# A hybrid decoder layer on eight cores: depthwise-convolution taps on TensorE for two channel chunks only, early taps on VectorE, and the LayerNorm's inverse deviation by Ln and Exp

### Which function is being tuned?

```python
def hybrid_layer(x, ...):
    x = x + 0.5 * swiglu(rmsnorm(x, g1), w1g, w1u, w1d)
    h = rmsnorm(x, gm)
    z = h @ w_in + b_in
    u = z[..., :C] * sigmoid(z[..., C:2*C])              # C = 512: 4 chunks of 128 channels
    p_in = z[..., 2*C:]
    u_ext = concatenate([conv_prev, u], axis=1)          # 30 positions of history
    c = depthwise_causal_conv(u_ext, w_dw, b_dw)         # 31 taps per channel
    c = silu(layernorm(c, ln_g, ln_b))                   # over the 512 channels
    q = multiscale_pool(concatenate([pool_prev, p_in], axis=1), ...)
    x = x + concatenate([c, q], -1) @ w_out + b_out
    return x + 0.5 * swiglu(rmsnorm(x, g2), w2g, w2u, w2d)
```

### Which lines change?

TensorE's taps: `PEK` gives 0 or 8 taps by group and chunk, and only chunks 2 and 3 of group 1 have 8; one weight load of diagonals instead of two. Chunks 0 and 1 accumulate their first 10 taps (`KH`) in a buffer of their own, so that they can start during the input projection; the tap after these writes the sum to its old place. The new tokens' products with their history move to the down projection of FFN 1 of group 0, and the products among the new tokens themselves become 16 small instructions. `Sqrt` and VectorE's reciprocal become `Ln` and `Exp(-0.5 x)` on ScalarE. The statistics of group 1's three tiles move from behind the third, fourth and fifth block to behind the fifth, sixth and seventh (`LN_AT`), and the steps behind them move too.

```diff
-CV = (0, 2)
-LN_AT = (4, 2)
+PEK = ((0, 0, 0, 0), (0, 0, 8, 8))
+KH = 10
+LN_AT = (4, 4)
 def cv_seq(G):
-    return [("c", G, c, t) for c in range(4) for t in range(len(TILES[G]))] if CV[G] else []
+    return [("c", G, c, t) for c in range(4) if PEK[G][c] for t in range(len(TILES[G]))]
...
# TensorE, conv(G)
-                for c in range(4):
-                    for t, (c0, N) in enumerate(TILES[G]):
+                for x in cv_seq(G):
...
-                        for k in range(4 * CV[G]):
+                    for k in range(PEK[G][c]):
...
# ScalarE
             def ln_std(G, t):
-                e.activation(out=ln_rstd[:, 0:N], in_=ln_rstd[:, 0:N], func=AF.Sqrt).then_inc(a_std.s, 1)
+                e.activation(out=ln_rstd[:, 0:N], in_=ln_rstd[:, 0:N], func=AF.Ln).then_inc(a_ln.s, 1)
+                e.wait_ge(a_ln.s, a_ln.at((G, t)))
+                e.activation(out=ln_rstd[:, 0:N], in_=ln_rstd[:, 0:N], func=AF.Exp, scale=-0.5).then_inc(a_std.s, 1)
             def ln_second(i):
-                if i == 1:
+                if i == 3:
                     ln_copies(1, 0)
-                elif i == 2:
+                elif i == 4:
                     ln_mean(1, 0)
                     ln_copies(1, 1)
                     ln_std(1, 0)
-                elif i == 3:
+                elif i == 5:
                     ln_mean(1, 1)
                     ln_copies(1, 2)
                     ln_std(1, 1)
-                elif i == 4:
+                elif i == 6:
                     ln_out(1, 0)
-                elif i == 5:
                     ln_mean(1, 2)
+                elif i == 7:
                     ln_std(1, 2)
                     ln_out(1, 1)
-                elif i == 7:
-                    ln_out(1, 2)
...
                 if i == 0:
                     store_y(BLOCKS[0][-1])
+                    ln_out(1, 2)
                 deviation(("out", b))
# VectorE
-                    acc = c32[G][:, c, 0:Np]
+                    early = c < 2 and k < KH
+                    acc = head[c][:, 0:Np] if early else c32[G][:, c, 0:Np]
+                    was = head[c][:, 0:Np] if c < 2 and k <= KH else acc
...
-            def ln_inverse(G, t):
+            def ln_prod(G, t):
                 e.wait_ge(a_std.s, a_std.at((G, t)))
-                e.reciprocal(out=ln_rstd[:, 0:N], in_=ln_rstd[:, 0:N]).then_inc(v_ln.s, 1)
-                e.wait_ge(v_ln.s, v_ln.at((G, t, 1)))
                 e.tensor_tensor(out=ln_mr[:, 0:N], in0=psg[t % 2][:, 0:N], in1=ln_rstd[:, 0:N], op=ALU.mult).then_inc(v_ln.s, 1)
...
             def beside_second(n):
-                if n < 4:
-                    conv(3 - n % 2 if n < 3 else len(pending["conv"]))
-                elif n == 6:
+                if n < 7:
+                    conv(3 - n % 2 if n < 6 else len(pending["conv"]))
+                elif n == 10:
                     ln_var(1, 0)
-                elif n == 7:
-                    ln_inverse(1, 0)
-                elif n == 8:
+                elif n == 11:
+                    ln_prod(1, 0)
                     ln_scale(1, 0)
-                elif n == 9:
+                elif n == 12:
+                    ln_shift(1, 0)
                     ln_var(1, 1)
-                    ln_shift(1, 0)
-                elif n == 10:
-                    ln_inverse(1, 1)
-                elif n == 11:
+                elif n == 13:
+                    ln_prod(1, 1)
                     ln_scale(1, 1)
-                elif n == 12:
+                elif n == 14:
+                    ln_shift(1, 1)
                     ln_var(1, 2)
-                    ln_shift(1, 1)
-                elif n == 13:
-                    ln_inverse(1, 2)
-                elif n == 14:
+                elif n == 15:
+                    ln_prod(1, 2)
                     ln_scale(1, 2)
-                elif n == 15:
-                    ln_shift(1, 2)
...
# down_phase, out_phase
+                    if (f, G) == (0, 0) and n % 4 == 2:
+                        sample_history(n // 4)
...
+                    if G == 0 and i < 7:
+                        conv(1)
                     if i:
                         normalise(("out", b - 1))
                     elif G == 1:
                         finish(("d2", b - 1))
+                        ln_shift(1, 2)
# around the input projections
                     z(0, c, t)
+                    if c >= 2:
+                        conv(2)
+            conv(2 * KH - 8)
+            conv(2)
...
                     z(1, c, t)
-            for c in range(4):
-                sample_conv(c)
+                    if c >= 2:
+                        conv(1)
+            for m in (3, 2, 1):
+                sample_new(m)
+            conv(2 * KH - 6)
...
-            conv(8)
+            sample_new(0)
...
-                    conv(3 if i >= 42 else 2)
+                    conv(3 if i % 4 == 0 else 2)
```

More of the change, by code:

```diff
@@ L167 @@
 WEIGHTS = ([("gu", 0, 0, j) for j in ALLJ] + [("wd", 0, 0, k) for k in range(DSL)]
-           + [("gu", 0, 1, 0)] + [("win", 0, c) for c in range(6)] + [("dg", 0, i) for i in range(CV[0])]
+           + [("gu", 0, 1, 0)] + [("win", 0, c) for c in range(6)]
            + [("gu", 0, 1, j) for j in ALLJ[1:]] + [("wd", 0, 1, k) for k in range(DSL)]
-           + [("win", 1, c) for c in range(6)] + [("dg", 1, i) for i in range(CV[1])] + [("wout", 0, k) for k in range(OSL)] + [("gu", 1, 0, j) for j in ALLJ] + [("wd", 1, 0, k) for k in range(DSL)]
+           + [("win", 1, c) for c in range(6)] + [("dg", 1, 0) for _ in cv_seq(1)[:1]] + [("wout", 0, k) for k in range(OSL)] + [("gu", 1, 0, j) for j in ALLJ] + [("wd", 1, 0, k) for k in range(DSL)]
            + [("gu", 1, 1, j) for j in ALLJ] + [("wd", 1, 1, k) for k in range(DSL)])
@@ L221, in build_program @@
     wout = din("wout", (OSL, 128, WSLOT))
-    wdiag = din("wdiag", (max(CV), 128, WSLOT))
+    wdiag = din("wdiag", (1, 128, WSLOT)) if cv_seq(1) else None
     wpool = din("wpool", (128, 4 * 128))
@@ L294, in build_program @@
         sums_t = [h32[:, o + i * HMAX:o + (i + 1) * HMAX] for i in range(2)]
-        sprod = h32[:, o:o + NSS * DSEQ * CONV_W].rearrange("p (s i k) -> p s i k", i=DSEQ, k=CONV_W)
+        sprod = qbuf[:, :, :].rearrange("p g n -> p (g n)").bitcast(F32)[:, 0:NSS * DSEQ * CONV_W].rearrange("p (s i k) -> p s i k", i=DSEQ, k=CONV_W)
+        head = [h32[:, HMAX // 2 + c * NP[1]:HMAX // 2 + (c + 1) * NP[1]] for c in range(2)]
+        assert HMAX // 2 + 2 * NP[1] <= 8 * HMAX // 2
         o += 2 * HMAX
@@ L299, in build_program @@
         o += 2 * NPS
-        sacc = h32[:, o:o + 4 * ST].rearrange("p (c n) -> p c n", n=ST)
-        assert o + 4 * ST <= JC * HMAX // 2
+        assert o <= JC * HMAX // 2
+        sacc = usext[:, :, :, :].rearrange("p c s n -> p (c s n)").bitcast(F32).rearrange("p (c n) -> p c n", c=4)[:, :, 0:ST]
         psext = psx[:, :, PX:].rearrange("p g (s n) -> p g s n", n=PH + DSEQ)
@@ L396, in build_program @@
         a_mean = sig("a_mean", ln_tiles)
+        a_ln = sig("a_ln", ln_tiles)
         a_std = sig("a_std", ln_tiles)
@@ L410, in build_program @@
         scaled = gb1
-        conv_order = [(G, c, k) for G in range(2) for p in (0, 2) for k in range(4 * CV[G], CONV_W) for c in (p, p + 1)]
+        conv_order = [(G, c, k) for G in range(2) for p in (0, 2) for k in range(PEK[G][p], CONV_W) for c in (p, p + 1)]
         v_cv = sig("v_cv", conv_order)
@@ L415, in build_program @@
         v_sum = sig("v_sum", [(G, g, k) for G in range(2) for g in range(4) for k in (("p", "s") if G else ("p",))])
-        v_sc = sig("v_sc", [(c, i) for c in range(4) for i in range(2)])
+        v_sc = sig("v_sc", [(c, i) for c in range(4) for i in range(3)])
+        v_sn = sig("v_sn", [(m, c) for m in (3, 2, 1) for c in range(4)])
         v_ut = sig("v_ut", range(4))
@@ L419, in build_program @@
         v_dd = sig("v_dd", [(G, g) for G in range(2) for g in range(4)])
-        v_ln = sig("v_ln", [(G, t, i) for G, t in ln_tiles for i in range(5)])
+        v_ln = sig("v_ln", [(G, t, i) for G, t in ln_tiles for i in range(4)])
         def weight_landed(n):
@@ L491, in unit @@
                     if u in AFTER_LN[g]:
-                        e.wait_ge(v_ln.s, v_ln.at((g, len(TILES[g]) - 1, 2)))
+                        e.wait_ge(v_ln.s, v_ln.at((g, len(TILES[g]) - 1, 1)))
                 free_g, free_u = free_pair(u)
@@ L542, in conv @@
                 n0 = WNO["dg", G, 0]
-                for i in range(CV[G]):
-                    e.wait_ge(*weight_landed(n0 + i))
+                e.wait_ge(*weight_landed(n0))
                 e.wait_ge(v_un.s, v_un.at(("z", G, 3, len(TILES[G]) - 1)))
-                if G == 1:
-                    e.wait_ge(v_hist.s, v_hist.at(3))
-                for c in range(4):
-                    for t, (c0, N) in enumerate(TILES[G]):
[L550 to L553, removed]
-                        for k in range(4 * CV[G]):
```

(112 more changed lines are left out.)

### Where does the old version spend its time?

One profiled execution on the slowest core, in us unless ns is written; L12 is line 12 of the kernel. 1 busy time (PEld: TensorE's weight loads), 2 busy tenths in 40 slices (PEclk: granted clock), 3 DMA queues, 4 the chain that ended last, 5 costly groups with the idle time before them and its releaser, 6 DMA issues.

```text
span 1184.2 us, 18827 instructions; the slowest of 8 cores (1180.1 to 1184.2 us)
## 1 busy us (share of the span) xinstructions
PE 1160.9 (98%) x6428; PEld 612.2 (52%) x6428; DVE 653.5 (55%) x806; ACT 396.2 (33%) x680; POOL 98.3 (8%) x177
## 2 busy tenths in 40 slices
PE   5999999999999999999999999999999999999997
PEld 4444444444566666444665444444444666666443
DVE  4133312222499999968387888899567422222232
ACT  6268411224313211152745413211456411111111
POOL 1100000010111110001100111111000100000000
PEclk8999999999999999999999999999999999999999
DMA  7999943269755554324975999767248994444221
GB/s 202 188 210 205 216 78 87 104 131 198 134 105 100 106 107 72 89 101 114 197 128 168 224 142 145 123 103 124 104 112 271 231 172 69 69 70 70 83 83 59
DMA packets 44618, 156.78 MB, mean 132 GB/s; under 512 B 5776, under 2 KB 6928, under 8 KB 44496
## 3 DMA queue, kind: packets, MB, share of 16 engines
q0 software_dynamic: 24992, 90.16, 46.7%
q1 hardware_dynamic: 13200, 43.55, 12.0%
q10 hardware_dynamic: 6336, 21.87, 4.7%
HBM read 210.55 MB, written 36.37 MB: 209 GB/s over the span
## 4 chain that ended last, share of the span: by engine, by line
PE 94%; DMA 2%; ACT 2%; issue 1%; DVE 1%; ACTq 0%; SPq 0%; DVEq 0%; POOLq 0%
PE psg L497 30%; PE psu L502 30%; PE psd L535 26%; PE psd L579 4%; PE pst L591 2%; DMA sb_stg<-xp 1%; PE psd L556 1%; DMA sb_w<-wgu 1%; ACT sb_xa L811 0%; PE psd L599 0%; ACT sb_xn L735 0%; PE psg L610 0%; PE psu L611 0%; DVE sb_stg L973 0%; DVE sb_xb L1090 0%
## 5 line engine op out<-in xcount | busy, mean ns | idle before, releaser
L535 PE MATMUL psd<-sb_w,sb_h 128*128 128x512 bf16 (+1 forms) x1496 | 326.1, 379 | 0.0
L949 DVE TENSOR_TENSOR sb_h<-psu,sb_sg 128x368 bf16<-128x368 f32 (+1 forms) x220 | 131.7, 599 | 251.7 <-PE psu L502 236.8
L700 ACT ACTIVATE sb_sg<-psg 128x368 f32<-128x368 f32 (+1 forms) x220 | 115.5, 525 | 412.3 <-PE psg L497 400.1
L535 PEld LDWEIGHTS psd<-sb_w,sb_h 128*128 128x128 bf16 (+1 forms) x1496 | 147.6, 99 | 171.7
L497 PE MATMUL psg<-sb_xb,sb_w 128*128 128x368 bf16 x1200 | 211.5, 319 | 0.3 <-ACT sb_sg L709 0.3
L502 PE MATMUL psu<-sb_xb,sb_w 128*128 128x368 bf16 x1200 | 211.5, 319 | 0.2 <-DVE sb_h L949 0.2
L497 PE MATMUL psg<-sb_xa,sb_w 128*128 128x512 bf16 x800 | 190.6, 381 | 6.0 <-ACT sb_xa L764 3.1
L502 PE MATMUL psu<-sb_xa,sb_w 128*128 128x512 bf16 x800 | 189.1, 379 | 0.0
L735 ACT ACTIVATE sb_xn<-sb_stg 128x1024 bf16<-128x1024 f32 (+1 forms) x67 | 70.7, 1055 | 250.3 <-DVE sb_stg L973 242.4
L502 PEld LDWEIGHTS psu<-sb_xb,sb_w 128*128 128x128 bf16 x1200 | 117.3, 98 | 70.0 <-issue 0.7
L497 PEld LDWEIGHTS psg<-sb_xb,sb_w 128*128 128x128 bf16 x1200 | 117.1, 98 | 70.3 <-issue 0.7
(11 more groups left out here) (110 smaller groups left out, 571.2 us busy)
## 6 DMA issues: line engine op xcount, KB each, us to landing
sb_w<-wgu POOLq DMA_DIRECT2D x88, 512.0 KB, 17.0
sb_w<-wd POOLq DMA_DIRECT2D x44, 512.0 KB, 5.2
xr<-sb_stg ACTq DMA_DIRECT2D x32, 512.0 KB, 5.0
sb_stg<-xr SPq DMA_DIRECT2D x32, 512.0 KB, 5.5
sb_stg<-xp SPq DMA_DIRECT2D x30, 512.0 KB, 10.6
xr<-bout POOLq DMA_DIRECT2D x16, 512.0 KB, 7.7
sb_w<-win POOLq DMA_DIRECT2D x12, 512.0 KB, 16.6
yp<-sb_stg SPq DMA_DIRECT2D x8, 512.0 KB, 2.6
```

The costliest lines, as they stand in the source:

```text
L535: ins = e.matmul(psd[DNO[x] % 2][0:rows, :], lhsT=h[:, j, c0:c0 + rows], rhs=flat_w(n0, flat), start=(j == 0), stop=(j == JC - 1))
L700: e.activation(out=dst[:, 0:N], in_=psg[UNIT_NO[u] % 2][:, 0:N], func=AF.Silu).then_inc(a_g.s, 1)
L949: e.tensor_tensor(out=h[:, j, c0:c0 + N], in0=psu[UNIT_NO[u] % 2][:, 0:N], in1=sg_t[k][:, 0:N], op=ALU.mult).then_inc(v_un.s, 1)
```

### How fast was the old version?

| | |
|---|---|
| time, median of 3 runs | 1186.75 us (1185.82 to 1187.95) |
| profiled execution, its own time | 1185.71 us |
| its span, slowest core | 1184.2 us (cores 1180.1 to 1184.2) |
| granted TensorE clock, mean | 0.995 to 0.998 |
| TensorE busy | 1160.9 us, 98% |
| VectorE busy | 653.5 us, 55% |
| ScalarE busy | 396.2 us, 33% |
| VectorE, input projection of group 0 (265 to 314) | 8.6 of 49 us |
| VectorE, FFN 1 of group 1, up part (314 to 473) | 157.5 of 159 us |
| VectorE, input projection of group 1 (566 to 611) | 21.8 of 45 us |
| VectorE, FFN 2 of group 0, up part (657 to 810) | 133.7 of 153 us |
| TensorE, a half block of down projection | 4.75 us |
| TensorE, a block of output projection (2 halves) | 3.45 us |
| LayerNorm of a 368-token tile: mean (L797), variance (L1077), square root (L802), product (L1084) | 0.46, 0.53, 0.51, 0.54 us |
| reciprocal of 128x368 (L1082) and of 128x1 (L955), VectorE | 2.44 and 0.16 us |

### What did the forecast say?

TensorE, busy for 98% of the span, was taken as the bound: 10 us idle plus 4 us of waits, less 1.5 us lost before and 7.1 us removed, makes 5.4 us slower. Predicted 1191.5 us, 8 in 10 between 1181 and 1197.

### Did it help?

Change in run time: +0.59%.

The changed kernel took 1194.13 us (median of 10 runs); the kernel before took 1186.46 us beside it. The ratio is 1.0059, with a 95% interval of 1.0048 to 1.0069: slower by 0.6%, which is 7.0 us (5.7 to 8.2). Three of the ten executions (1239 to 1334 us) ran in a slow state of the chip, with one die at a lower clock, and are not in the ratio; the other seven took 1191.68 to 1194.42 us, with a median of 1193.67 us. The forecast was 1191.5 us, between 1181 and 1197.

What follows compares the result with a forecast made beforehand.

Steps and rivals of the forecast that it cites:

- What leaves TensorE: Diagonal taps of chunks 0 and 1, 48 of 96 matmuls, leave TensorE: half of 14.17 us, 7.1 us off.
- The chain at the end of the second LayerNorm: Serial ScalarE and VectorE steps before the output projection's first eviction: 19.6 us, in which TensorE idles some 10 us.
- Ln and Exp: Third tile's steps in the second LayerNorm's last chain: 3.6 us with a table load each, 1.3 us less if shared.
- The second round of waits: After the 10 us idle, TensorE waits about 4 us more for the shift, third tile's swish and first transposes.
- The early work on VectorE: VectorE's 16 more taps, the early ones beside the input stages where it has idle time: 0 to 1 us of new waits.
- The strongest way to the other side: LayerNorm chain runs beside TensorE without holding up an eviction; the 7.1 us come through, 1179.7 us; chance of faster 0.2.

### Why was the prediction right, and which of its terms missed?

The forecast was slower by about 5 us, at 1191.5 us; the kernel became slower by 7.0 us (a ratio of 1.0059), at 1194.13 us. The main cause of the outcome is where the second LayerNorm was put: its steps stand so late in the down projection that its last tile is still under way when the output projection starts. With those steps alone put back the kernel took 1183.75 us, and the stretch from the start of that down projection to the start of the last one fell from 292.87 to 281.30 us. Those steps alone, put late in the kernel before, lengthened the same stretch from 281.68 to 292.83 us and gave 1198.37 us.

- **What leaves TensorE (right).** The prediction took 7.1 us off for half of the diagonal taps. They took 14.17 us before and 7.08 us after. With the LayerNorm and the early work of group 0 back at their old places the kernel took 1180.34 us, a ratio of 0.9932 (0.9912 to 0.9951) to the kernel before, which is 8.1 us (5.8 to 10.5) less; 7.1 us lies inside.
- **The chain at the end of the second LayerNorm (right in place and close in size).** The prediction summed 19.6 us of ScalarE's and VectorE's steps in turn, from VectorE's residual of the seventh block's second half to its first eviction of the output projection, and had TensorE idle for 10 us of it. In the trace the residual starts at 882.41 us, and the first eviction is through at about 901.2 us, 18.8 us later. TensorE's waits in it are 1.72, 1.08 and 6.48 us, 9.3 us. The first is for the swish of the LayerNorm's first tile, the other two are for evictions.
- **Ln and Exp (mis-sized).** They were priced with a table load each, 3.6 us, and 1.3 us less as the other case. The trace shows the other case: one load of 1.28 us, Ln at 897.07 us and Exp at 897.67 us with none between, 2.4 us. The page "ScalarE: Activation LUTs" of the Trainium skill says in its section "Table sets: the hidden batching unit" that one set holds both; the trace agrees, with that one load. For the outcome the pair hardly mattered: the chain with square root and reciprocal lengthened the stretch by 11.15 us, and the one with Ln and Exp by 11.19 us.
- **The second round of waits (close in sum, wrong in parts).** The prediction had 4 us for evictions and first transposes. The trace has 2.30 us before the transposes, and 1.37 us that it did not foresee: after the 6.48 us wait eight matmuls took 3.10 instead of 1.73 us, at a granted clock of 0.54. Less the 1.5 us that the kernel before lost at this place, the prediction had 12.5 us in all, or 11.2 us with one table load for Ln and Exp; the stretch grew by 11.19 us. That it meets the second figure so closely is in part luck, as the clock made up for a shorter wait.
- **The early work on VectorE (wrong).** This is the step that failed: the prediction gave it 0 to 1 us and put nothing for it into its sum, because VectorE was busy for only 8.6 of 49 us beside group 0's input projection. From the first down projection to the second the changed kernel lost 3.34 us. A product of the new tokens with their history, 4.4 us, stood ahead of the down projection's last residual, and 16 taps in one batch, 19.3 us, ahead of the products that TensorE needed next. With both moved back the stretch took 287.61 us, as before the change (287.60 us); what each costs alone no run shows. For group 1's early taps the step held: the stretch with group 1's input projection took 138.16 us before and 138.15 us after. The share of idle time was read as room, but the batch came at the end, when only part of that time was left; and the history products, which stand before the input projection, were not priced at all. From the first down projection to the last the changed kernel lost 8.0 us where the forecast had 4.7 us; the 3.34 us make up about that difference.
- **The strongest way to the other side** was that the LayerNorm runs beside TensorE without holding up an eviction. It held evictions up, and another order alone did not undo that: with the evictions ahead of the last tile's steps the kernel still took 1191.69 us, as the transposes then waited 3.78 us. Only with the steps at their earlier place did TensorE wait for no eviction there; its one wait was 0.82 us, for the first transposes.

Not isolated by a run is the 0.6 us by which the stretch with the taps gave back some of its 7.09 us. The trace puts 0.44 us of it at the first transposes of group 0's output projection, which waited 0.28 us for a normalised block from VectorE; there VectorE now has a tap behind the evictions of each output block.

### What carries over to other kernels?

Work of a side engine is hidden only if its whole chain ends before the bound engine needs what stands behind it: sum the chain across both side engines, in the order of their queues, from the last input to the first eviction that TensorE waits for. Statistics that come two blocks later are not a question of busy time: in the 18.8 us of that chain VectorE was busy for 7.6 us and ScalarE for 14.8 us, and yet TensorE stood still, because each of them waited for the other's step. And before a batch is moved into an engine's idle stretch, ask how much of that stretch is left when the batch's inputs arrive.

### What did the runs show of the hardware?

TensorE's clock was at its lower level behind the long waits, which I had not expected of a kernel in which TensorE is busy for 97% of the time. The stretch behind the 6.48 us wait of the changed kernel, and the one behind the 3.78 us wait when evictions go first (columns: window, its us, busy us and instructions of TensorE, its weight loads, VectorE, ScalarE, GpSimd, granted clock, DMA share, GB/s):

```profile
901.30:904.40 3.10, 3.03 (x8) 1.11 (x9) 2.99 (x4) 0.64 (x2) 0.00 (x0) 0.54 0.07 29
904.50:912.00 7.50, 5.31 (x25) 2.22 (x23) 3.28 (x6) 6.40 (x11) 0.00 (x0) 1.00 0.75 263
```

```profile
906.80:910.80 4.00, 3.93 (x17) 2.05 (x18) 3.88 (x5) 2.36 (x4) 0.00 (x0) 0.57 0.93 267
```

0.54 and 0.57 mean that most of the stretch ran at 1.2 GHz, the lower of the two levels; in the changed kernel it was 1.00, which is 2.4 GHz, from 890 to 895 us, behind the waits of 1.72 and 1.08 us, and again from 904.5 us on. It cost 1.37 us there, once. In the kernel before, whose longest wait here was 1.20 us, the clock stayed at 1.00. The page "TensorE: Matmul & The Clock Gate" of the Trainium skill says in its Part 1 that the slow clock is the default state and that activity releases it; the trace agrees, with 0.54 right behind the idle time and 1.00 after it.
